# Order of three VectorE steps behind the first feed-forward stage, and 256-column chunks for one memory projection

## The edit

Three edits. On VectorE, behind the final norm of the first block, `norm_split(2)` (the low parts of the new norm) now stands ahead of the `low` of the weight group `("zc", 0)`, and the sum of the first memory chunk ahead of both. On ScalarE the rounding of the group two behind `("zc", 1)` stands ahead of `zc_tanh`. The keys of the other two heads of the memory, `("kv", 1)`, are computed as two chunks of 256 columns in mode "H" instead of one of 512 in mode "C", and TensorE waits for the sum of each.

```diff
-    for c in range(1, 3):
-        add_kv(c)
+    for i in range(2):
+        add(("kv", 1, i), w["w_xkv_2"], 0, KD, [(0, NB + i * 256, 256)], 256)
+    add_kv(2)
...
 ScalarE
             kv_high(1)
             low_part(in2(cs))
+            split_high(chunks[("zc", 1)][0][0] + LEAD + 1)
             zc_tanh()
...
-            ahead_of_half(("kv", 1), 0)
+            ahead_of(("kv", 1, 0), "H")
+            act.wait_ge(sem.x_low, 2)
+            low_part(k_mem[:, 0:2, :])
             moba_turned(0)
-            ahead_of_half(("kv", 1), 1)
-            kv_in(1)
+            ahead_of(("kv", 1, 1), "H")
+            low_part(k_mem[:, 2:4, :])
+            me.seen("half_sum", 2)
...
 VectorE
             scale_x()
-            ahead_of(("kv", 0, 0), "H")
+            me.used += 1
+            me.pairs += 1
             half_total(k_mem[:, 0:2, :])
             norm_split(2)
-            ahead_of(("kv", 0, 1), "H")
+            split_low(chunks[("kv", 0, 0)][0][0] + LEAD + 1)
+            me.used += 1
+            me.pairs += 1
             half_total(k_mem[:, 2:4, :])
+            split_low(chunks[("kv", 0, 1)][0][0] + LEAD + 1)
             k_mem_low(0)
...
             conv_dw(24, 28)
-            ahead_of_half(("kv", 1), 0)
+            ahead_of(("kv", 1, 0), "H")
+            half_total(k_mem[:, 0:2, :])
             conv_dw(28, DW_TAPS)
             conv_bias()
-            ahead_of_half(("kv", 1), 1)
+            ahead_of(("kv", 1, 1), "H")
+            half_total(k_mem[:, 2:4, :])
             ahead_of(("kv", 2), "T")
...
 TensorE
-            products(("kv", 1), "C", is_mem=True, at={4: turn_first})
+            products(("kv", 1, 0), "H", is_mem=True)
+            turn_first()
             pe.wait_ge(sem.v2_in, 2)
+            products(("kv", 1, 1), "H", is_mem=True)
+            pe.wait_ge(sem.half_sum, me.seen("half_sum"))
             pe.wait_ge(sem.mo_t, me.seen("mo_t", 4))
             moba_values(0, bank[4])
             spatial()
             products(("kv", 2), "T", is_mem=True, at={4: group_mean})
             pe.wait_ge(sem.act_hl, me.seen("act_hl"))
-            pe.wait_ge(sem.kv_in, 4)
+            pe.wait_ge(sem.half_sum, me.seen("half_sum"))
```

More of the change, by code:

```diff
@@ L1012, in kv_in @@
             def kv_in(c):
[L1013 to L1017, removed]
+                copy_pair(v_high[c - 2][:, 0, :], v_high[c - 2][:, 1, :], sem.kv_in)
             def xq_high(i):
@@ L1850, in kv_low @@
                 for i, b in enumerate(pair):
-                    dve.wait_ge(sem.kv_in, 2 * c + i + 1)
+                    dve.wait_ge(sem.kv_in, 2 * c + i - 1)
                     tt(v_low[c - 2][:, i, :], b[:, :], f32(v_high[c - 2][:, i, :]), SUB).then_inc(sem.x_low, 1)
```

## What the kernel has to compute

```python
x = first_block(...)                       # ends with rmsnorm(x, final_norm_g)
# second block
h = rms_norm(x, pre_mix_g)
z = h @ w_in                               # za (2*256), q, k, v (3*512), zc (2*256)
yc = conformer_conv(zc, ...)               # a * sigmoid(g), 31 taps, group norm, swish
...
m = rms_norm(mem, mem_g)                   # 256 memory rows
k, v = split(m @ w_xkv)                    # 1024 columns of keys (4 heads of 256), 1024 of values
```

## The kernel as it stood

| | before |
|---|---|
| time, median of 3 runs | 747.65 us |
| the profiled execution's own time | 747.14 us |
| its span | 745.4 us |
| TensorE (PE) busy | 737.5 us, 99% |
| VectorE (DVE) busy | 532.4 us, 71% |
| ScalarE (ACT) busy | 408.0 us, 55% |
| mean granted TensorE clock | 0.999 |
| `low` of weights on VectorE (L1334) | 120 times, 2278 ns each |

### Its profile

One profiled execution on the slowest core, in us unless ns is written; L12 is line 12 of the kernel. 1 busy time (PEld: TensorE's weight loads), 2 busy tenths in 40 slices (PEclk: granted clock), 3 DMA queues, 4 the chain that ended last, 5 costly groups with the idle time before them and its releaser, 6 DMA issues. The chain is left out here.

```text
span 745.4 us, 9905 instructions
## 1 busy us (share of the span) xinstructions
PE 737.5 (99%) x4024; PEld 634.3 (85%) x4024; DVE 532.4 (71%) x628; ACT 408.0 (55%) x519; POOL 39.3 (5%) x69
## 2 busy tenths in 40 slices
PE   9999999999999999999999999999999999999996
PEld 9988888889988888888888897788987888888885
DVE  6888946885766666666789999786758655566564
ACT  6678378544545545444763585674647443454442
POOL 0200002120000000000200000020003000000000
PEclk9999999999999999999999999999999999999999
DMA  9966365554565456666466536364165566555531
GB/s 340 287 229 223 128 242 209 170 172 168 174 222 170 170 173 204 210 203 213 157 198 205 191 113 226 116 234 148 44 215 169 159 218 226 174 207 181 165 120 57
DMA packets 81373, 138.39 MB, mean 186 GB/s; under 512 B 3884, under 2 KB 42672, under 8 KB 81200
## 3 DMA queue, kind: packets, MB, share of 16 engines
q1 hardware_dynamic: 79472, 132.69, 53.2%
q10 hardware_dynamic: 1856, 5.06, 1.9%
HBM read 136.69 MB, written 1.05 MB: 185 GB/s over the span
## 5 line engine op out<-in xcount | busy, mean ns | idle before, releaser
L1334 DVE TENSOR_TENSOR low<-raw,high 128x2048 fp32r<-128x2048 f32 (+1 forms) x120 | 271.3, 2278 | 101.9 <-ACT high L702 96.3
L702 ACT ACTIVATE high<-raw 128x2048 fp32r<-128x2048 f32 (+3 forms) x134 | 234.6, 1769 | 108.2 <-PE wide L2120 84.5
L2120 PE MATMUL wide<-act_hl,high 128*128 128x512 f32 (+1 forms) x960 | 239.0, 364 | 0.3 <-DVE act_hl L1399 0.2
L2120 PEld LDWEIGHTS wide<-act_hl,high 128*128 128x128 f32 x960 | 171.0, 190 | 28.6 <-issue 0.5
L2120 PE MATMUL wide<-high,act_hl 128*128 128x512 f32 x528 | 170.1, 394 | 0.5 <-DVE act_hl L1431 0.3
L2120 PE MATMUL wide<-act_hl,low 128*128 128x256 f32 x832 | 160.1, 282 | 0.0
L2120 PEld LDWEIGHTS wide<-act_hl,low 128*128 128x128 f32 x832 | 127.6, 191 | 2.7 <-DVE low L1382 0.2
L2120 PEld LDWEIGHTS wide<-high,act_hl 128*128 128x128 f32 x528 | 99.1, 188 | 23.4 <-issue 1.5
L2120 PE MATMUL wide<-low,act_hl 128*128 128x512 f32 x264 | 102.9, 390 | 0.0
L702 ACT ACTIVATE arena<-wide 128x512 f32<-128x512 f32 x62 | 35.1, 596 | 94.5 <-PE wide L2120 94.3
L2120 PE MATMUL bank<-high,hid_hl 128*128 128x512 f32 x256 | 80.1, 389 | 0.0
(11 more groups left out here) (219 smaller groups left out, 698.6 us busy)
## 6 DMA issues: line engine op xcount, KB each, us to landing
raw<-in_w_ff_dram SPq DMA_DIRECT2D x32, 1024.0 KB, 5.4
raw<-in_w_in_dram SPq DMA_DIRECT2D x27, 1024.0 KB, 5.3
raw<-in_w_ffn_in_dram SPq DMA_DIRECT2D x40, 512.0 KB, 4.9
raw<-in_w_ffn_out_dram SPq DMA_DIRECT2D x11, 1024.0 KB, 6.9
raw<-in_w_xkv_dram SPq DMA_DIRECT2D x8, 1024.0 KB, 5.0
raw<-in_w_o_dram SPq DMA_DIRECT2D x4, 1024.0 KB, 5.0
raw<-in_w_out_dram SPq DMA_DIRECT2D x4, 1024.0 KB, 5.3
raw<-in_w_xq_dram SPq DMA_DIRECT2D x4, 1024.0 KB, 5.2
```

What stands on the lines that cost most here:

```text
L702: return act.activation(dst, src, func, **k)
L1334: tt(part(low, g), part(raw, g), f32(part(high, g)), SUB).then_inc(sem.low_by_dve, 1)
L2120: return pe.matmul(dst, lhs, rhs, start=start, stop=stop, skip_group_check=loose)
```

## On the chip

Run time went up by 1.0%.

The changed kernel takes 755.0 us (median of 5 runs, 754.39 to 755.8) against 747.4 us for the kernel before (5 runs, 747.18 to 748.11): 1.0100 times as long, 95% interval 1.0086 to 1.0115. It is slower by 7.6 us. The profiled execution has a span of 752.9 us where that of before had 745.4.

What follows compares the result with a forecast made beforehand. TensorE, busy almost without a gap, was taken to bound the kernel. The terms +4.15 + 1.3 - 0.5 - 0.2 gave +4.7 us, so 752.4 us, with 750.2 to 755.2 in 8 of 10 cases.

Steps and rivals of the forecast that it cites:

- The later start of `zc`: At the first zc product: TensorE waits for the weight's low part, starting at about 380.5 instead of 376.34, 4.15 us lost.
- The clock: Behind TensorE's idle stretch ahead of zc: whether the granted clock stays at 1.00 was left open, allowed for in the upper bound.
- The wait at the memory keys: Ahead of the attention's values: TensorE, there at 452.0, waits for VectorE's sum, done at 453.3; another 1.3 us lost.
- small waits: On VectorE: small waits that now vanish win back some 0.5 us of the loss at the memory keys.
- mode H: At the other heads' memory keys: as many columns in 64 matmuls as mode C in 96, a gain of 0.2 us.
- The rounding ahead of the tanh: On ScalarE, rounding moved ahead of the zc tanh: claimed to be off the path, with no term in the sum.

## Afterwards

### Why the prediction was right in its direction and too small

The forecast was 752.4 us (750.2 to 755.2), 4.7 us above before; 755.0 us were measured against 747.4, 7.6 us more, inside the range and near its upper end. Positions in a trace are counted here from the first product of the memory keys, which lies ahead of everything that was moved.

**The main cause.** VectorE made the low part of the first `zc` weight behind the norm's low parts instead of ahead of them, and TensorE, which is otherwise always busy, stood idle for 4.43 us and then ran its first `zc` pairs at half its clock. With VectorE's order behind the norm alone put back the changed kernel took 748.8 us; 6.2 of the 7.6 us were back. Before, that low part was done in time in which VectorE could do nothing else, while the norm was being turned and rounded; the change left this time empty (1.84 us idle). And before, TensorE began `zc` at 376.34 us on the first of the norm's low parts, which took from 375.32 to 378.54; now it had to wait for all of them (3.22 us) and for the weight's 2.28 us behind them.

**The later start of `zc`.** Forecast: 4.15 us, because the weight's low part now comes behind all of the norm's. Measured: 17.64 us against 13.44, 4.20 us. This step held.

**The clock.** The forecast let the sum be worked out at full clock, and left the clock to its upper bound. This is the term that was missing. Behind the idle time pairs of matmuls (512 and 256 columns) came every 0.64 us instead of 0.35, in the 5 us around the restart the granted clock was 0.66 on average (1.2 GHz for part of them), and the first five pairs took 3.18 us against 1.80 before: 1.38 us. With the memory keys computed as before and the rest as changed it was 1.57 us, over six pairs. With 18 spare matmuls in the gap the clock stayed at 1.00 and a pair took 0.35 us from the second on. The Trainium skill, page "TensorE: Matmul & The Clock Gate", section "HAM oscillation — how this bites in real kernels", says that TensorE drops to its slow clock when waits for data part its groups of matmuls, so that the next group starts cold. The trace agrees: 4.43 us of waiting, and a granted clock of 0.66 in the 5 us in which TensorE resumed.

**The wait at the memory keys.** Forecast: 1.3 us, since TensorE must now wait ahead of the attention's values for a sum that VectorE makes behind a weight's low part. The wait is there, and costs 1.71 us; with the sum made first (and the norm order put back) it was gone and the kernel took 746.76 us instead of 748.8. Under this term two numbers were off, and nearly cancelled, so that its size is right partly by luck. VectorE fell back by 3.80 us (its second `zc` sum came 31.01 us behind the first memory product instead of 27.21) and not by 2.2. With the gap filled, and so no slow clock, it fell back by 2.61 us (29.82); the other 1.19 us come from the slow clock, which held up the product that ScalarE copies for this sum. TensorE came later too, about 5.0 us instead of 3.85.

**What is won back.** Forecast: 0.5 us in small waits and 0.2 us by mode H. Measured: 0.34 us (a wait of 0.38 us for the first sum of `q2`, at 398.82 in the trace of before, is gone) and 0.21 us (12.70 us for the keys in mode H, 12.91 in mode C). The Trainium skill, page "TensorE: Matmul & The Clock Gate", section "Back-to-back issue gap", gives an isolated matmul 2.5 ns beyond the time of its columns. 32 matmuls fewer would be 0.08 us by that figure, an estimate; the trace's 0.21 us decides.

**The rounding ahead of the tanh.** The forecast called it off the path. It is no part of the loss, but it isn't without effect either: with the norm order put back, VectorE no longer waits 2.49 us for that rounding and is 1.45 us earlier at the memory keys, which cut the wait there. The wait for the first sum of `q2`, the 0.34 us above, is also gone in every kernel that has this edit, so the gain probably belongs to it. It was not run alone.

**What stays open.** The terms read from the trace sum up to 6.7 us, the medians differ by 7.6 (6.4 to 8.6 by the interval). In the profiled executions 0.91 us of the 7.5 lie ahead of the first moved instruction, and in five other executions of nearly the same code this start varies by 0.5 us. Whether part of it belongs to the changed kernel was not tested. The cost of the slow clock may also differ from one execution to the next: of the changed kernel's five, the two with a mean granted clock of 0.994 had spans of 753.6 and 754.1 us, the three with 0.996, the traced one among them, 752.6 to 753.3 us. No trace of the two longer ones exists to show where their clock was low.

### What to carry to other kernels

An engine's list is a queue: before something is moved ahead in it, look at what the engine was doing in the time in which the moved work can't start yet. Work that used to fill such a gap and is due next on the bottleneck engine doesn't get cheaper when it moves behind. And price an idle stretch of TensorE with the slow matmuls behind it, not by its length alone: here 4.2 us of lateness cost 5.6 in the traced execution.

### What the runs showed of the hardware that was not expected

The same 4.43 us of waiting cost a different number of slow pairs. In the trace of the changed kernel the clock fell about 0.4 us before TensorE resumed, and three pairs took 0.64 us each behind a first one of 0.78; with the memory keys computed as before it fell about 0.3 us after TensorE had resumed (the granted clock is 0.93 in the microsecond of the restart and 0.50 in the next three), and five pairs took 0.64 us each behind a first one of 0.52. The clock was back at 1.00 about 0.4 and 0.3 us into the microsecond from 384 us (0.79 and 0.87), so it was low for about as long in both. In the same stage, from the first `zc` product to the attention's scores, a pair at full clock took 0.347 us on average in four of the profiled executions and 0.353 us in the other two (the one with VectorE's order put back, and the one with the gap filled), although the matmuls and their order are the same and the granted clock was 1.00; over 96 pairs that is 0.6 us. What decides between the two isn't known.
